# Reordered work at the branch seams and at the end of a gated merge, with the first merged rows split in two parts

### Which function is being tuned?

```python
g = jax.nn.sigmoid(gates).reshape(bsz, t_len, N_BRANCH, D_MODEL)
merged = g[:, :, 0] * (o_a @ w_branch[0]) + g[:, :, 1] * (o_b @ w_branch[1]) + g[:, :, 2] * (o_c @ w_branch[2])
return merged @ w_out, s_f, s_b
...
x = x + g1 * rmsnorm(y_lat, norm_w[l, 1])
m_lat = expert_choice_moe(modulate(rmsnorm(x, norm_w[l, 2]), sh2, sc2), router_w[l], exp_w13[l], exp_w2[l])
```

### Which lines change?

At the end of a branch the four `o_split` steps of the next one now stand directly behind the merge step, ahead of the conditioning sum of that step. The split of the output weights is parted into `out_hi` (ScalarE) and `out_lo` (VectorE) steps; the first two high halves and the first low half now stand ahead of the last merge step and wait only until the first gate unit of that step is used. The first 128 merged rows get a buffer of their own, `mt_first`; they are split in two parts (columns 0 to 6 and column 7 of eight), within the last merge step on VectorE and ahead of its second half. The last conditioning row is finished (`ada_norm`) after all splits.

```diff
--- before.py
+++ after.py
@@ -183,17 +183,17 @@
     steps += [("first_units",)] + [("dft2", g, par) for g in range(4) for par in range(2)] + [("ws_turn",)]
     steps += [("o_split", 0, g) for g in range(4)] + [("combine", g) for g in range(4)]
     for q, (b, j) in enumerate(MERGE):
-        if j == 0 and q:
-            steps += [("o_split", b, g) for g in range(4)]
-        if q == len(MERGE) - 1:
-            steps += [("out_split", 0)]
         steps += [("merge", q)] + ([("vv_norm",)] if q == 0 else [])
+        if j == NK - 1 and q + 1 < len(MERGE):
+            steps += [("o_split", b + 1, g) for g in range(4)]
         steps += [("mix", g, j) for g in {1: (0,), 2: (1, 2), 3: (3,)}.get(q, ()) for j in range(2)]
         if ADA_AT.get(q - 1, 0) % 2:
             steps += [("ada_rows", ADA_AT[q - 1] // 2)]
         if q in ADA_AT:
             steps += [("ada_sum", ADA_AT[q])]
-    steps += [("out_split", 1), ("m_split", 0), ("out_split", 2), ("m_split", 1), ("out_split", 3)]
+        if q == len(MERGE) - 2:
+            steps += [("out_hi", 0), ("out_hi", 1), ("out_lo", 0)]
+    steps += [("m_first",), ("out_lo", 1), ("out_hi", 2), ("out_lo", 2), ("m_split", 1), ("out_hi", 3), ("out_lo", 3), ("ada_norm", 7)]
     for t in range(NT):
         steps += [("y", t)] + ([("m_split", t + 2)] if t + 2 < NT else []) + [("y_norm", t)]
         steps += [("h2_turn", t - 1)] if t else []
@@ -299,6 +299,7 @@
         out_lo = place("out_lo", AT_H, 2 * BLK, F32R)[:].rearrange("p (n k c) -> p n k c", n=2, k=NK)
         mt_hi = place("mt_hi", AT_V, 2 * D, F32R)[:].rearrange("p (s k t) -> p s k t", s=2, k=NK)
         mt_lo = place("mt_lo", AT_V + 2 * D, 2 * D, F32R)[:].rearrange("p (s k t) -> p s k t", s=2, k=NK)
+        mt_first = place("mt_first", AT_V + 6 * D, 2 * D, F32R)[:].rearrange("p (s k t) -> p s k t", s=2, k=NK)
 
 
         ident = sb("ident", [P, P])
@@ -1015,13 +1016,13 @@
                                      start=True, stop=True).then_inc(G.full, 1)
                 elif kind == "y":
                     t = st[1]
-                    pe.wait_ge(mt_lo_done, t + 1)
+                    pe.wait_ge(mt_lo_done, t + 2)
                     for n in range(2):
                         bank = claim(G, st + (n,))
                         for k in range(NK):
                             if t == 0 and k % 4 == 0:
                                 pe.wait_ge(out_lo_done, 2 * n + k // 4 + 1)
-                            hi, lo = mt_hi[:, t % 2, k, :], mt_lo[:, t % 2, k, :]
+                            hi, lo = (mt_hi[:, t % 2, k, :], mt_lo[:, t % 2, k, :]) if t else (mt_first[:, 0, k, :], mt_first[:, 1, k, :])
                             nc.tensor.matmul(bank[:], hi, out_hi[:, n, k, :], start=(k == 0), stop=False)
                             nc.tensor.matmul(bank[:], hi, out_lo[:, n, k, :], start=False, stop=False)
                             mm = nc.tensor.matmul(bank[:], lo, out_hi[:, n, k, :], start=False, stop=(k == NK - 1))
@@ -1365,15 +1366,22 @@
                         nc.scalar.activation(sig[j], bank[:], ACT.Sigmoid).then_inc(G.freed(key), 1)
                     split_unit(3 * q + 5)
                     split_unit(3 * q + 6)
-                elif kind == "out_split":
+                elif kind == "out_hi":
                     u = st[1]
                     act.wait_ge(d_out_w[u], 16)
                     if u == 0:
+                        act.wait_ge(m_used, len(MERGE))
+                    elif u == 2:
                         act.wait_ge(*G.filled(("gate", len(MERGE) - 1, 1)))
                     nc.scalar.copy(out_hi[:, u // 2, u % 2 * 4:u % 2 * 4 + 4, :], out_raw[u]).then_inc(out_hi_done, 1)
+                elif kind == "m_first":
+                    act.wait_ge(m_lo_done, MERGE_UNITS)
+                    for ks, merged in ((slice(0, NK - 1), 4 * NK - 3), (slice(NK - 1, NK), 4 * NK - 1)):
+                        act.wait_ge(merged_done, merged)
+                        nc.scalar.copy(mt_first[:, 0, ks, :], mT[:, ks, 0:P]).then_inc(mt_hi_done, 1)
                 elif kind == "m_split":
                     t = st[1]
-                    if t == 0:
+                    if t == 1:
                         act.wait_ge(merged_done, 4 * NK)
                         act.wait_ge(*branch_stream(len(MERGE) - 1).filled(("branch", len(MERGE) - 1, 1)))
                     elif t >= 2:
@@ -1384,11 +1392,15 @@
                     for n in range(2):
                         key = ("y", t, n)
                         bank = take(G, key)
+                        if t == 0 and n == 0:
+                            act.wait_ge(*G.filled(("y", 0, 1)))
                         if t >= 2 and n == 0:
                             act.wait_ge(d_h2[t % 2], 16 * (t // 2))
                             act.wait_ge(*G.filled(("h2_turn", t - 2, 1)))
                         nc.scalar.copy(ybuf[t % 2][:, n * HALF:(n + 1) * HALF], bank[:]).then_inc(G.freed(key), 1)
                     act.wait_ge(*G.drained(("y", t, 1)))
+                    if t == 0:
+                        act.wait_ge(rows_done, 8)
                     nc.scalar.activation(flat, ybuf[t % 2], ACT.Square, scale=1.0 / math.sqrt(D),
                                          accum_out=ss[:, t:t + 1]).then_inc(y_ss, 1)
                     act.wait_ge(x1_done, t + 1)
@@ -1760,6 +1772,11 @@
                             if q > NK:
                                 dve.wait_ge(merged_done, 2 * (q - NK) - 1 + j)
                             nc.vector.tensor_tensor(gated[j], bank[:], sig[j], ALU.mult).then_inc(stream.freed(key), 1)
+                        if q == len(MERGE) - 1 and j == 0:
+                            for part, ks in enumerate((slice(0, NK - 1), slice(NK - 1, NK))):
+                                dve.wait_ge(mt_hi_done, part + 1)
+                                nc.vector.tensor_tensor(mt_first[:, 1, ks, :], mT[:, ks, 0:P], mt_first[:, 0, ks, :].bitcast(F32),
+                                                        ALU.subtract).then_inc(mt_lo_done, 1)
                     split_unit(3 * q + 6)
                 elif kind == "ada_sum":
 
@@ -1775,28 +1792,28 @@
                     dve.sem_inc(ada_added, 1)
                     if part % 2:
                         dve.sem_inc(ada_summed, 1)
-                elif kind == "ada_rows":
+                elif kind == "ada_norm" or kind == "ada_rows" and st[1] < 7:
                     nn = st[1]
                     seg, j = nn // 2, nn % 2
-                    bank = take(G, st)
+                    bank = take(G, ("ada_rows", nn))
                     dve.wait_ge(d_rows, 32 * (nn + 1))
                     dst = rows[:, seg, j * HALF:(j + 1) * HALF]
                     step(nc.vector.tensor_tensor(dst, bank[:], ada_bias, ALU.add))
-                    dve.sem_inc(G.freed(st), 1)
+                    dve.sem_inc(G.freed(("ada_rows", nn)), 1)
                     if seg == 1:
                         dve.sem_inc(rows_done, 1)
                     elif seg == 2:
                         nc.vector.scalar_tensor_tensor(dst, dst, 1.0, norm_row, ALU.add, ALU.mult).then_inc(rows_done, 1)
                     else:
                         nc.vector.tensor_tensor(dst, dst, norm_row, ALU.mult).then_inc(rows_done, 1)
-                elif kind == "out_split":
+                elif kind == "out_lo":
                     u = st[1]
                     dve.wait_ge(out_hi_done, u + 1)
                     cut = (slice(None), u // 2, slice(u % 2 * 4, u % 2 * 4 + 4))
                     nc.vector.tensor_tensor(out_lo[cut], out_raw[u], out_hi[cut].bitcast(F32), ALU.subtract).then_inc(out_lo_done, 1)
                 elif kind == "m_split":
                     t = st[1]
-                    dve.wait_ge(mt_hi_done, t + 1)
+                    dve.wait_ge(mt_hi_done, t + 2)
                     nc.vector.tensor_tensor(mt_lo[:, t % 2], mT[:, :, t * P:(t + 1) * P], mt_hi[:, t % 2].bitcast(F32),
                                             ALU.subtract).then_inc(mt_lo_done, 1)
                 elif kind == "y_norm":
```

### Where does the old version spend its time?

The page is one execution under the profiler, slowest core; times in us unless marked ns, Lnnn a source line. Parts: engine busy times, 40 slices in busy tenths (PEclk is TensorE's granted clock), DMA queues, the critical chain, the costliest instruction groups (busy, mean ns, idle before and its releaser), DMA issues.

```text
span 1806.0 us, 21583 instructions
## 1 busy us (share of the span) xinstructions
PE 1661.6 (92%) x8101; PEld 1380.1 (76%) x8101; DVE 1082.0 (60%) x1216; ACT 784.8 (43%) x952; POOL 277.9 (15%) x261
## 2 busy tenths in 40 slices
PE   8999999999999999999999899439999999999990
PEld 2787888888887888888788788338888888888870
DVE  3546455546313552354544645668988988998865
ACT  4633242423211511211211233327777777777752
POOL 1020202020000100011111100421312222221203
PEclk9999999999999999999999999669999999999995
DMA  8220000101131212234434523649999999999975
GB/s 336 88 70 24 24 24 18 36 24 30 30 87 36 59 44 69 70 102 126 130 109 134 165 100 110 249 133 361 396 400 396 389 397 399 388 394 400 388 270 198
DMA packets 148757, 325.29 MB, mean 180 GB/s; under 512 B 9008, under 2 KB 71120, under 8 KB 147664
## 3 DMA queue, kind: packets, MB, share of 16 engines
q1 hardware_dynamic: 144080, 307.55, 46.3%
q0 software_dynamic: 4608, 16.78, 3.7%
HBM read 299.13 MB, written 25.17 MB: 180 GB/s over the span
## 4 chain that ended last, share of the span: by engine, by line
PE 81%; DVE 10%; DMA 4%; ACT 2%; issue 2%; SPq 0%; POOL 0%; DVEq 0%; ACTq 0%; POOLq 0%
PE bank L1088 10%; PE bank L1090 10%; PE bank L1089 10%; PE bank L825 5%; PE bank L826 5%; PE bank L827 5%; PE bank L1002 5%; PE bank L1004 5%; PE bank L1003 5%; PE bank L736 3%; DMA r_v<-in_w_in 3%; PE bank L880 2%; PE bank L752 2%; DVE r_oa L1774 2%; PE bank L1025 2%
## 5 line engine op out<-in xcount | busy, mean ns | idle before, releaser
L1867 DVE TENSOR_TENSOR w_lo<-r_w,w_hi 128x2048 fp32r<-128x2048 f32 x186 | 424.3, 2289 | 61.8 <-ACT w_hi L1418 61.8
L1418 ACT CAST w_hi<-r_w 128x2048 fp32r<-128x2048 f32 x186 | 356.2, 1916 | 88.3 <-PE bank L1090 88.3
L1088 PE MATMUL bank<-w_hi,m_x 128*128 128x512 f32 x512 | 206.1, 403 | 0.0
L1090 PE MATMUL bank<-w_hi,m_x 128*128 128x512 f32 x512 | 200.9, 392 | 0.0
L1089 PE MATMUL bank<-w_lo,m_x 128*128 128x512 f32 x512 | 200.6, 392 | 0.0
L1523 DVE TENSOR_TENSOR wm<-r_v,wm 128x512 fp32r<-128x512 f32 x72 | 59.5, 830 | 191.1 <-ACT wm L1200 190.9
L1200 ACT CAST wm<-r_v 128x512 fp32r<-128x512 f32 x72 | 43.4, 621 | 290.4 <-DMA r_v<-in_w_in 209.6
L1002 PE MATMUL bank<-h_hi,wm 128*128 128x512 f32 x384 | 152.7, 398 | 0.0
L1003 PE MATMUL bank<-h_lo,wm 128*128 128x512 f32 x384 | 149.5, 389 | 0.0
L1004 PE MATMUL bank<-h_hi,wm 128*128 128x512 f32 x384 | 149.5, 389 | 0.0
L825 PE MATMUL bank<-h_hi,wz 128*128 128x512 f32 x352 | 142.8, 406 | 0.0
(11 more groups left out here) (334 smaller groups left out, 3372.7 us busy)
## 6 DMA issues: line engine op xcount, KB each, us to landing
r_w<-in_exp_w SPq DMA_DIRECT2D x192, 1024.0 KB, 7.8
r_v<-in_w_in SPq DMA_DIRECT2D x112, 256.0 KB, 3.0
r_c<-in_ada_w SPq DMA_DIRECT2D x16, 1024.0 KB, 5.3
r_v<-in_w_branch SPq DMA_DIRECT2D x24, 256.0 KB, 6.3
r_w<-in_ada_w SPq DMA_DIRECT2D x4, 1024.0 KB, 7.8
r_a<-in_x SPq DMA_DIRECT2D x8, 512.0 KB, 15.1
moe<-r_w SPq DMA_DIRECT2D x8, 512.0 KB, 4.0
r_v<-in_x SPq DMA_DIRECT2D x8, 512.0 KB, 4.9
```

The costliest lines, as they stand in the source:

```text
L1088: nc.tensor.matmul(bank[:], x_hi, whi[to][:, k, cut], start=first, stop=False)
L1090: mm = nc.tensor.matmul(bank[:], x_lo, whi[to][:, k, cut], start=False, stop=last)
L1418: nc.scalar.copy(whi[slot(u)], raw[slot(u)]).then_inc(hi_done, 1)
L1867: nc.vector.tensor_tensor(wlo[slot(u)], raw[slot(u)], whi[slot(u)].bitcast(F32), ALU.subtract).then_inc(lo_done, 1)
```

### How long did it take before?

| what | value |
|---|---|
| median of 3 runs | 1806.81 us |
| profiled execution, its own time | 1808.17 us |
| its span | 1806.0 us |
| TensorE busy over the span | 1661.6 us, 92% |
| VectorE / ScalarE busy | 60% / 43% |
| merge steps 8 to 23 on TensorE | about 752 to 1024.6 us of the span |
| products of one weight unit (24 matmuls, starts 0.228 us apart at full clock) | 5.5 us |
| y tiles and router matmuls on TensorE | 1030.8 to about 1154 us |

### What was expected?

TensorE was taken as the busy engine, with the chain of conditioning sum, SyncE issues, loads, splits and products as slower; +8.2 - 4.1 - 1.8 = +2.3 us, shaded to +2, gave 1808.8 us, range 1802.5 to 1812.5.

### What happened to the run time?

Run time stayed within half a per cent, up by 0.33%.

The changed kernel takes 1812.69 us (median of 7 runs, 1810.22 to 1813.37) against 1806.4 us for the kernel before in the same comparison (1803.7 to 1807.28). The ratio is 1.0033, with a 95% interval of 1.0022 to 1.0045: slower by a third of a per cent, or 6 us. The likeliest case had been put at 1808.8 us, with a range up to 1812.5; the median lies 0.2 us above that upper end.

A forecast was written before the change was run, and what follows sets the result against it.

The forecast's parts named there:

- Step 1: First seam: the 3.4 us stop and its clock loss are not won, but reappear as waits for weight units.
- Step 2: Both seams: chain delayed 9.6 us, so TensorE takes the last second-gate unit 8.2 us later.
- Step 3: End of merge: the 5.1 us stop shrinks to about 1 us (4.1 gained), and 1.8 us of slow clock goes.
- the slow stretch: Behind the stop ahead of the first output rows: 5.3 us at granted clock 0.63, costing some 1.8 us, should go.
- The prediction's +2.3: Whole kernel: net slowdown in us, summed as +8.2 - 4.1 - 1.8.
- the shading: Whole sum: +2.3 lowered to +2 us, as the chain may have slack where ScalarE waited for TensorE.
- The strongest way to the other side: Both stops: loads absorb the delay, stops and clock losses go, 11.4 us, 1795.4 us; faster by over 0.2% had chance 0.2.

The follow-up runs named there:

- The end alone: Against the kernel before: output weights split early and first merged rows in two parts, branch splits left behind the conditioning sum; 1801.92 us, ratio 0.9976.
- the seams alone: Against the kernel before: only the branch splits moved ahead of the conditioning sum at both seams, end unchanged; 1816.03 us, ratio 1.0056.

### Why the kernel became slower, and where the prediction was off

Times of the changed kernel's profile are again raised by 1.94 us where they are set against those before, since that profile is so much ahead before the change acts.

**The main cause.** At each seam between two branches VectorE of the changed kernel does the four low halves of the next branch (4.6 to 5.7 us) ahead of the conditioning sum; SyncE waits for that sum, issues a 1 MB conditioning load, and only behind it the next weight units. This loop of sum, issue, landing, rounding, products and next sum was already the slower of the two chains in the kernel before: the second gate unit of step 17, the first unit issued behind the sum at the second seam, was ready 6.5 us ahead of TensorE's need, that of step 23 only 1.5 us. Each seam lengthened it. TensorE then stopped nine times for weight units and gate banks, 11.1 us in all, and the merge ended 10.5 us later. Moving the splits alone made the kernel 10.2 us slower (ratio 1.0056, 1.0039 to 1.0073); with the whole change and the weight units issued ahead of the wait for the sum and of the conditioning load, all these stops were gone and the kernel took 1796.24 us (ratio 0.9951). So the loss came by way of the loads. Whether the wait or the place behind the 1 MB load weighs more, no run tells.

**Step 1, that a seam's gain returns as waits for weight units: right.** The stop for the branch's low halves fell from 3.4 to 1.4 us, and stops for units, and for gate banks behind them, came in its place, the longest of 3.4 us at the first unit issued behind the delayed sum.

**Step 2, the size of that delay: too small, and this is most of the miss.** The prediction had the chain delayed by 9.6 us, 5.0 at the first seam and 4.6 at the second, and TensorE 8.2 us late at the last second-gate unit. Measured: 5.0 at the first seam (769.18 against 766.17, with 1.94 us of offset), some 5.5 at the second, and another 1.3 in the six steps after it, 11.8 in all; the merge ended 10.5 us late. At the second seam the split took 5.72 us and not 4.63; it now stands directly behind the gated products and starts (894.92) while GpSimd still adds them (893.15 to 896.15). The last 1.3 us are the pace of the loop after the seam (1021.39 - 914.53 = 106.9 us against 1011.51 - 905.93 = 105.6). Of them 0.7 us lie in the last unit alone, whose rounding began 8.6 us after its issue against 7.9 before; no run isolates a cause.

The Trainium skill, "VectorE: DVE Perf Modes", section "Two Vector instructions with no wait between them", says that the second SBUF input of a Vector instruction is read through an interface shared with GpSimd. The trace agrees: the split, an instruction with two SBUF inputs, took 4.63 us with GpSimd idle; it took 5.72 us where GpSimd's adds still ran at its start, and 5.38 us, again beside such an add, in the changed kernel with the weight units issued first. No run took the adds away, so this cause is likely and not shown.

**Step 3, the gain at the end of the merge: mechanism right, size too large.** The prediction counted 4.1 us from the shorter stop ahead of y and 1.8 us from the slow stretch behind it. The stop shrank by 4.0 us (5.15 to 1.16), and the granted clock stayed at 1.00 where it had been 0.63. But the first row tile of y became only 0.5 us shorter (12.83 to 12.34 us from its first matmul to that of the next tile): it now has two stops for the output weights' low halves (0.38 and 0.27 us idle, 1.1 us of lost matmul starts), which the prediction did not charge. The end alone brought 3.9 us in the timed runs (ratio 0.9976, 0.9966 to 0.9986).

**The sum again.** 10.5 later at the end of the merge, minus 4.0, minus 0.5, is +6.0 us at the end of the first y tile; the timed difference is +6.3. The prediction's +2.3, shaded to +2, was short by 2.3 us in the chain and 1.3 in the tile, and the shading, for slack where ScalarE had waited for TensorE, went the wrong way: the chain gave none back, it came 2.2 us later than the 9.6 us that were counted.

**The strongest way to the other side.** It named a time of 1795.4 us, 11.4 us below the kernel before, if the loads absorbed the delay. They did not. In the kernel in which SyncE's order lets them do so the stops at the seam and ahead of y were indeed gone, and it took 1796.24 us, 9.6 us below the kernel before beside it (1805.81). So the condition was not met, and the 11.4 us were 1.8 us too many even with it met; they too held the slow stretch behind the second stop at its full 1.8 us and no stops inside the first tile. They also put the stop ahead of y at 4.6 us, where the sum above has 4.1.

**What the prediction did not see.** With SyncE's order alone changed in the kernel before, the 3.4 us stop at the branch seam vanished (1802.2 us, ratio 0.9978). The prediction had asked only what moving the split would do to it. The profile names VectorE's low half as the releaser, but VectorE itself was late: between 895.75 and 900.38 it split, behind a sum that had started late because a unit landed late (ScalarE had waited 13.5 us for its load).

### What carries over to other kernels?

Before work is moved ahead of something on an engine that looks idle, ask who issues what behind it. An engine 60% busy can sit in a loop with the load queue, and then each microsecond put ahead of the signal that frees the queue can delay every later load; compare when a load's result is ready with when it is needed, at each pass, and see whether the margin shrinks. Where one queue issues both urgent and lazy loads, issue the urgent ones ahead of the wait that belongs to the lazy ones: here that one condition, on top of the change, took the kernel from 6.3 us above the kernel before to 9.6 us below it, while the best reordering on the compute engines alone won 3.9 us.

### What did the runs show of the hardware?

A stop of 3.3 to 3.5 us did not always cost clock. In the kernel before, the 3.44 us stop at the seam was followed, 1 us after TensorE resumed, by a stretch at a granted clock near half, 1.6 us lost (columns: length, busy, granted clock, DMA share, GB/s):

```profile
897.00:900.44 3.44, 0.00 (x1) 1.00 0.93 332
900.44:905.00 4.56, 4.56 (x13) 0.63 0.79 229
```

The same stop in the kernel with only the end changed (3.51 us), and stops of 3.38 and 3.34 us in the whole change and with the seams alone, show no slow matmul at all behind them. The stops of 5.15 us ahead of y were followed by slow matmuls in all three kernels that have them. With the seams alone (columns as above):

```profile
912.90:916.30 3.40, 0.20 (x1) 1.00 0.66 195
916.30:921.00 4.70, 4.56 (x20) 1.00 0.02 5
1034.60:1039.80 5.20, 0.05 (x1) 0.79 1.02 277
1039.80:1045.00 5.20, 5.20 (x13) 0.56 0.36 142
```

During the long stop the clock fell from 1.0 to about half (2.4 and 1.2 GHz) and stayed low for several microseconds of full work. So for this kernel a saved stop of some 3.4 us should be credited with its own length, and the clock behind it only as a chance: it fell behind one of four. The Trainium skill, "TensorE: Matmul & The Clock Gate", Part 1, says that the monitor behind the clock runs freely, so that the point of a change varies with where the work falls on it; the four stops of nearly one length that came out two ways agree with that.
